# The order of the 32 small matmuls in the output step of a state-space scan: two heads alternating, or one head at a time

## What was changed

Inside the `out` step the loops are nested differently. Before, for each pair of heads, the product is the outer loop and the two heads of the pair the inner one, so that consecutive matmuls write the two partition halves in turn. After, the four products of one head follow each other, then those of the next head. Operands, accumulation order of each head, waits and the signal at the end are unchanged.

```diff
-                    products = [(lambda h, d=d: xtok[:, c, h], inner(g, c, d)) for d in (0, 1)]
-                    products += [(lambda h, d=d: st[:, d, c, h], outer(g, c, d)) for d in (0, 1)]
-                    for r in range(0, 8, 2):
-                        for i, (x, w) in enumerate(products):
-                            for half in (0, 1):
-                                o = ps[half * 64:half * 64 + 64, b, (r // 2) * 128:(r // 2 + 1) * 128]
-                                last = e.matmul(o, x(slice((r + half) * 64, (r + half) * 64 + 64)), w[:, r + half, :], start=(i == 0), stop=(i == 3))
+                    for r in range(8):
+                        o = ps[(r % 2) * 64:(r % 2) * 64 + 64, b, (r // 2) * 128:(r // 2 + 1) * 128]
+                        h = slice(r * 64, r * 64 + 64)
+                        e.matmul(o, xtok[:, c, h], inner(g, c, 0)[:, r, :], start=True, stop=False)
+                        e.matmul(o, xtok[:, c, h], inner(g, c, 1)[:, r, :], start=False, stop=False)
+                        e.matmul(o, st[:, 0, c, h], outer(g, c, 0)[:, r, :], start=False, stop=False)
+                        last = e.matmul(o, st[:, 1, c, h], outer(g, c, 1)[:, r, :], start=False, stop=True)
                     last.then_inc(*ssd_done.mark(("y", g, c), *[("group read", g)] * (c == 3)))
```

## What the kernel has to compute

```python
def ssd_scan(xs, la, bm, cm, h0, with_output):
    ...
    cb = jnp.einsum('bclgn,bcsgn->bgcls', cc, bc)
    scores = cb[:, :, None] * jnp.exp(segsum(ac))
    y_diag = jnp.einsum('bgrcls,bcsgrp->bclgrp', scores, xc)
    y_off = jnp.einsum('bclgn,bcgrpn,bgrcl->bclgrp', cc, states[:, :-1], jnp.exp(cs))
    return (y_diag + y_off).reshape(Bsz, L, G, R, P).astype(xs.dtype), final

def ssd_bidir(xs, bm, cm, dt, la, h0f, h0b, with_output):
    ...
    y = yf + jnp.flip(yb, axis=1) if with_output else None
```

## Where the time went without the edit

| | |
|---|---|
| median of 3 runs | 2110.82 us (2110.19 to 2111.61) |
| profiled execution, time / span | 2110.82 us / 2109.5 us |
| TensorE matmul (PE) busy | 2003.1 us, 95% of the span |
| VectorE (DVE) / ScalarE (ACT) / GpSimd (POOL) busy | 1060.3 / 923.1 / 810.4 us |
| mean granted TensorE clock | 0.987 of full speed |
| chain of waits, by engine | PE 76%, DVE 10%, ACT 6%, POOL 3% |
| chain of waits, line 1074 (the `out` matmuls) | 2% |

### One profiled run, no edit

One profiled execution on the slowest core, in us unless ns is written; L12 is line 12 of the kernel. 1 busy time (PEld: TensorE's weight loads), 2 busy tenths in 40 slices (PEclk: granted clock), 3 DMA queues, 4 the chain that ended last, 5 costly groups with the idle time before them and its releaser, 6 DMA issues.

```text
span 2109.5 us, 28815 instructions
## 1 busy us (share of the span) xinstructions
PE 2003.1 (95%) x11586; PEld 1623.5 (77%) x11586; DVE 1060.3 (50%) x1703; ACT 923.1 (44%) x1825; POOL 810.4 (38%) x452
## 2 busy tenths in 40 slices
PE   6989999989999999999999999998899999999997
PEld 5867787868787777888778888877677777788886
DVE  5577867674455556533544441147754555711112
ACT  3475757474444444323434442234544443522222
POOL 1211212123523314564434444443653431744443
PEclk9999999999999999999999999999999999999998
DMA  7245544463211114334243324344122322333231
GB/s 291 73 153 166 192 159 171 155 206 115 85 41 51 34 47 190 110 92 143 95 150 120 99 89 137 105 141 132 43 70 60 87 62 90 125 103 94 92 109 60
DMA packets 89685, 239.33 MB, mean 113 GB/s; under 512 B 27472, under 2 KB 30672, under 8 KB 88144
## 3 DMA queue, kind: packets, MB, share of 16 engines
q1 hardware_dynamic: 86144, 228.83, 33.5%
q10 hardware_dynamic: 3408, 8.65, 1.1%
HBM read 222.61 MB, written 14.29 MB: 112 GB/s over the span
## 4 chain that ended last, share of the span: by engine, by line
PE 76%; DVE 10%; ACT 6%; POOL 3%; issue 2%; DMA 2%; SPq 1%; ACTq 0%; DVEq 0%; POOLq 0%
PE ps L812 20%; PE ps L813 19%; PE ps L814 19%; PE ps L1074 2%; PE ps L1142 1%; ACT stt__94 L1426 1%; PE ps L1155 1%; PE ps L1130 1%; POOL wlo L2580 1%; ACT whi L1279 1%; PE ps L869 1%; PE ps L1051 1%; DMA modwc<-in_w_mod 1%; DVE ec L2122 1%; PE ps L871 1%
## 5 line engine op out<-in xcount | busy, mean ns | idle before, releaser
L2580 POOL TENSOR_TENSOR wlo<-raww,whi 128x1024 fp32r<-128x1024 f32 (+3 forms) x251 | 586.3, 2342 | 947.3 <-ACT whi L1279 946.4
L1279 ACT CAST whi<-raww 128x1024 fp32r<-128x1024 f32 (+2 forms) x284 | 284.9, 1006 | 201.2 <-PE ps L814 160.1
L812 PE MATMUL ps<-hT_h,whi 128*128 128x512 f32 (+1 forms) x688 | 259.1, 377 | 1.2 <-ACT dtT L1348 0.5
L813 PE MATMUL ps<-hT_l,whi 128*128 128x512 f32 (+1 forms) x688 | 250.6, 364 | 0.0
L814 PE MATMUL ps<-hT_h,wlo 128*128 128x512 f32 (+1 forms) x688 | 250.5, 364 | 0.0
L812 PE MATMUL ps<-H_h,whi 128*128 128x512 f32 x480 | 190.6, 397 | 6.3 <-ACT qk L1602 3.5
L813 PE MATMUL ps<-H_l,whi 128*128 128x512 f32 x480 | 187.9, 391 | 0.0
L814 PE MATMUL ps<-H_h,wlo 128*128 128x512 f32 x480 | 187.5, 391 | 0.0
L1878 DVE SCALAR_TENSOR_TENSOR gt<-gt,ps 128x512 f32<-128x512 f32 x40 | 27.5, 687 | 245.6 <-PE ps L814 245.6
L812 PEld LDWEIGHTS ps<-hT_h,whi 128*128 128x128 f32 x688 | 129.9, 189 | 26.4 <-issue 4.9
L813 PEld LDWEIGHTS ps<-hT_l,whi 128*128 128x128 f32 x688 | 130.0, 189 | 22.2 <-issue 2.6
(11 more groups left out here) (529 smaller groups left out, 4524.7 us busy)
## 6 DMA issues: line engine op xcount, KB each, us to landing
ec<-csd SPq DMA_DIRECT2D x32, 1024.0 KB, 8.2
raww<-in_w_up SPq DMA_DIRECT2D x44, 512.0 KB, 3.6
raww<-in_w_mod SPq DMA_DIRECT2D x32, 512.0 KB, 4.0
raww<-in_w_xbc SPq DMA_DIRECT2D x24, 512.0 KB, 5.0
raww<-in_w_gl SPq DMA_DIRECT2D x24, 512.0 KB, 3.5
raww<-in_w_z SPq DMA_DIRECT2D x16, 512.0 KB, 5.1
raww<-in_w_g SPq DMA_DIRECT2D x16, 512.0 KB, 3.4
raww<-in_w_os SPq DMA_DIRECT2D x16, 512.0 KB, 3.6
```

Of the source, the lines that this page charges most:

```text
L812: e.matmul(o, whi[:, i, c], hi(k)[:, t0:t1], start=(k == 0), stop=False)
L813: e.matmul(o, whi[:, i, c], lo(k)[:, t0:t1], start=False, stop=False)
L1279: e.copy(o, x.rearrange("p (k c) -> p k c", c=64) if p == plan.first["dt", 0] else x).then_inc(*w_high.mark(("high", p)))
L2580: e.tensor_tensor(o, x, h.bitcast(F32), ALU.subtract).then_inc(*p_wlow.mark(("split", p), ("raw free", p)))
```

## Measured

New time over old: 1.0051, so slower.

The kernel with the change takes 2122.66 us (median of 4 runs, 2120.24 to 2124.28), beside 2111.22 us before (median of 4 runs, 2110.19 to 2113.2): ratio 1.0051, interval 1.0035 to 1.0067. All runs of the changed kernel on record lie between 2114.63 and 2128.39 us.

The account below looks back on a forecast made before the run. TensorE was taken to bound three of four groups; 31 us from twelve later steps plus the first group's steps made 37 us, about 50 without overlap, likeliest 40: 2150 us, range 2136 to 2168.

Parts of the forecast that it names:

- TensorE is the limit in three of four groups, and in the first VectorE hides part: Later groups: TensorE busy all 40.00 us between 260 and 300 us; first group: it waits 1.84 us before an output step.
- the three steps that hide: First group's output steps except its last: each can hide about 1.6 us behind VectorE and was charged 1 us.
- Two small matmuls that write different halves of the output partitions run side by side: Output step before the change: 64 records in 3.64 us, 57 ns each, taken as two records overlapping.
- After the change only the record at each change of head finds company, so 57 slots, 6.2 us, 2.6 us more a step: Changed output step: eight records queue on one half, overlap only at seven head changes; 57 slots at an estimated 109 ns.
- The sum: Whole kernel: 31 us for twelve later steps, 2.6 us and three times 1 us in the first group; together 37 us.
- without overlap: Changed output step with no overlap at head changes: 3.4 us more a step, about 50 us in all.
- The strongest way to the other side: Output step: 57 ns come from only 64 stationary columns, order costs nothing, 2110.5 us; chance of the same time 0.05.

## Afterwards

### Why the prediction was wrong

The main cause of the measured outcome: by putting the four matmuls of a head together, each output step on TensorE grew from 3.64 to 4.47 us, because for four records at its start and four at its end one column half of the array (the half that writes output partitions 0 to 63, or 64 to 127) has no work, and each of the seven changes of head delays the next stream by about 55 ns. A record takes 109 ns on its half, called a slot here, so the first is worth four slots, 0.44 us, and the second 0.39 us. 13 of the 16 steps are on the path that sets the end, 13 x 0.83 = 10.8 us; measured were 0.51% of 2111 us, also 10.8 us. So close a match is partly luck: the interval of the ratio, 1.0035 to 1.0067, is 7.4 to 14.1 us.

Point by point:

- **TensorE is the limit in three of four groups, and in the first VectorE hides part.** Right in the main. In the first group TensorE waited 3.4 us over two output steps for VectorE before the change and 1.7 us after it: the first two steps' 0.83 us came out of these waits. From the start of the group's first output step to the end of its fourth the time grew by 1.1 us, where the four steps grew by 3.3 us together, so little more than one of the four is paid. In the later groups the same stretch grew by 3.19, 3.09 and 3.21 us, all but the whole of it. The forecast charged 1 us to each of the three steps that hide, which followed from its longer step. It did not name one wait in the last group: ahead of that group's first output step TensorE waited 4.12 us for VectorE before the change and 4.01 us after it.
- **Two small matmuls that write different halves of the output partitions run side by side.** Right. With the order of before and the halves on lines of their own, the trace shows records of the two halves starting within about 10 ns of each other and each half starting one every 109 ns. The Trainium skill, TensorEngine Tiling (Array Packing), section Tiling Modes, says that different tiles can load weights and multiply in parallel; these starts agree.
- **After the change only the record at each change of head finds company, so 57 slots, 6.2 us, 2.6 us more a step.** Wrong; this is the step that failed. It took the records to start strictly in program order, which leaves one half idle in most slots. In the trace after the change the second head's first record starts (251.24 us) together with the first head's fifth, ahead of three records that stand earlier in the program (251.35, 251.46 and 251.57 us). So a step has 36 slots, not 57. The Trainium skill, TensorE: Matmul & The Clock Gate, Part 3, in "What overlaps and what doesn't", calls matmuls "strict FIFO, no reordering" in start and end; for starts on different column halves this trace differs, and the measurement decides.
- **The sum.** With 109 ns a slot, 55 ns for each turn to the other half and 0.15 us for the start and the end together, three sizes read from these same traces, one count of slots fits all five measured orders (a turn is the matmuls of one half that stand together before the other half has its own): turns of one product, the order of before, 32 x 0.109 + 0.15 = 3.64 us (measured 3.64, from which the 0.15 is taken); turns of two products, one delay seen, 3.69 (3.70); turns of one head, the change, 36 x 0.109 + 7 x 0.055 + 0.15 = 4.46 (4.47); turns of two heads 52 slots and three delays 5.98 (5.99); all even then all odd heads 60 slots and one delay 6.75 (6.75). The forecast's own 57 slots against 32 make 2.7 us rather than the 2.6 it wrote, and without overlap 3.5 rather than 3.4; that is not where it went wrong. The step length, not the path, was mis-sized: with all even heads ahead of all odd ones a step is 3.11 us longer, and the kernel took 2158.07 us, 2.06% or about 44 us more. That is 13 x 3.11 = 40 us and the rest in the first group, where that step outgrows VectorE's slack. With turns of two heads a step is 2.35 us longer, and the kernel took 1.5% or about 32 us more, beside 13 x 2.35 = 31 us. So a step longer by 2.6 us, as forecast, would have cost not far from the forecast 37 us (an estimate by the same count).
- **The strongest way to the other side, that the order costs nothing because 64 columns are cheap by themselves.** It did not hold for this order, but the distance to it was small, for a reason the forecast did not weigh: with turns of two products instead of one the kernel took 2113.4 us, 0.9997 of before (0.9987 to 1.0007). Turns of four records cost nothing that the time shows, turns of eight cost the 0.83 us a step; lengths between were not tried.

The range was drawn around whole and no overlap at the changes of head; a lookahead across queued records, with a sum of about 11 us, was not among its cases.

The profiled executions alone would mislead by a little: their spans differ by 7.3 us only (2116.8 - 2109.5), though the last output step ends 8.1 us later (515.86 - 507.77). The execution profiled after the change, 2116.8 us, is also shorter than the shortest of the four timed ones, 2118.9 us. Stages between the groups vary by more than a step: from the last output step of the second group to the first of the third, 67.25 us passed in the run with the order of before on new lines and 65.74 us in that with turns of two products, whose step is 0.05 us longer. The last group's first output step took 6.06 us before and 6.83 us after the change, at a mean granted clock of 0.57 (460 to 468 us) and 0.63 (466 to 474 us), so partly at 1.2 and partly at 2.4 GHz, behind the wait of some 4 us; with turns of two products it took 3.67 us at 1.00 (460 to 467 us), behind a wait of 2.40 us. The medians and the step lengths carry the reading, not one pair of spans.

What makes the limit four records (records, pairs that make up one float32 matmul, or loads of stationary columns) stays open: all orders tried used the same kind of matmul. Whether the engine looks ahead in one queue, or each half has a short queue that is filled in program order, could give starts like these; the runs do not tell them apart.

### What to carry to other kernels

Where small matmuls write different column halves of the array, let their order alternate so that not more than four records of one half (two float32 matmuls) stand ahead of the next of the other (tried with float32 and 128 moving columns alone). Shorter turns gained nothing here that the time shows; in longer ones only the first and the last four records of a turn had company on the other half. Before pricing a reordering, ask how far the engine can look past what is queued, and give the answer "some records" a case of its own beside "none" and "all". Then price a step by slots and count the steps without slack before them: 0.83 us on 13 of 16 steps, and little on the first three, where the idle time in which TensorE waited for VectorE took up most of it.

### What the runs showed of the hardware

In these traces TensorE starts a matmul on one column half ahead of up to three earlier ones of the other half that have not started: the stream of the next turn began beside the 5th of 8, the 13th of 16 and the 29th of 32 records. A stream that begins on a half pays about 55 ns once: its second record follows after 160 to 170 ns instead of 109 (251.24 to 251.41 us after the change). And a float32 matmul of 128 moving columns is two records that take a slot of 109 ns each at full clock on a half, with or without company on the other half: alone, four follow each other in 0.44 us (263.31 to 263.74 to 264.18 us with all even heads first).
